# Finishing the last down chunk stream by stream, and norming one stream ahead of the other, at three seams

**Profiler page.** How to read it: one execution, slowest core, us unless ns; L and a number is a source line. 1 busy time by engine, 2 the same in 40 slices (tenths; PEclk the granted TensorE clock), 3 DMA queues, 4 the chain that set the end, 5 groups by cost and what they waited for, 6 DMA issues and landing times.

```text
span 2540.7 us, 38697 instructions
## 1 busy us (share of the span) xinstructions
PE 2451.1 (96%) x14394; PEld 2145.7 (84%) x14394; DVE 1510.3 (59%) x2424; ACT 890.1 (35%) x1088; POOL 417.8 (16%) x381
## 2 busy tenths in 40 slices
PE   6998889999999998999999999999999999999999
PEld 5998879999888887767778888778888789998999
DVE  7666758967887673355487776642222365555444
ACT  4444454454222223432232222232222232244443
POOL 2111532211111013432211110011110101001110
PEclk7999989999999998999999999999999999999999
DMA  8777736854554553121235545422222231134455
GB/s 290 274 266 259 272 125 216 273 188 169 206 197 175 187 174 128 63 74 40 81 133 193 187 171 185 156 83 99 97 80 92 104 132 67 67 117 166 165 175 172
DMA packets 79871, 400.08 MB, mean 157 GB/s; under 512 B 8816, under 2 KB 12912, under 8 KB 54704
## 3 DMA queue, kind: packets, MB, share of 16 engines
q1 hardware_dynamic: 77216, 393.39, 44.8%
q0 software_dynamic: 1056, 3.67, 0.4%
q10 hardware_dynamic: 1520, 1.95, 0.2%
HBM read 396.88 MB, written 2.10 MB: 157 GB/s over the span
## 4 chain that ended last, share of the span: by engine, by line
PE 84%; DVE 7%; ACT 3%; DMA 3%; issue 2%; POOL 0%; ACTq 0%; SPq 0%; DVEq 0%; POOLq 0%
PE pg L1105 24%; PE pg L1106 24%; PE pg L1107 24%; DMA raw<-w_d 2%; PE pg L1164 2%; PE pg L1166 2%; PE pg L1165 2%; DVE Yl L2022 1%; PE px L1800 1%; ACT whi L650 1%; DVE wlo L1869 1%; DVE TMP L2031 1%; ACT whi L655 1%; DMA raw<-w_t 1%; DVE wlo L1874 1%
## 5 line engine op out<-in xcount | busy, mean ns | idle before, releaser
L1105 PE MATMUL pg<-Yh,whi 128*128 128x256 f32 (+1 forms) x2808 | 953.7, 340 | 40.0 <-DVE Yl L2022 26.4
L1106 PE MATMUL pg<-Yl,whi 128*128 128x256 f32 (+1 forms) x2808 | 942.9, 336 | 0.0
L1107 PE MATMUL pg<-Yh,wlo 128*128 128x256 f32 (+1 forms) x2808 | 942.1, 335 | 0.0
L1874 DVE TENSOR_TENSOR wlo<-raw,whi 128x2048 fp32r<-128x2048 f32 (+1 forms) x202 | 416.3, 2061 | 526.2 <-ACT whi L655 525.5
L1105 PEld LDWEIGHTS pg<-Yh,whi 128*128 128x128 f32 x2808 | 540.1, 192 | 107.3 <-issue 23.5
L1107 PEld LDWEIGHTS pg<-Yh,wlo 128*128 128x128 f32 x2808 | 540.3, 192 | 52.7
L1106 PEld LDWEIGHTS pg<-Yl,whi 128*128 128x128 f32 x2808 | 540.7, 193 | 51.5
L655 ACT ACTIVATE whi<-raw 128x2048 fp32r<-128x2048 f32 (+1 forms) x202 | 348.4, 1725 | 570.4 <-PE pg L1107 527.4
L1105 PE MATMUL pg<-Hh,whi 128*128 128x256 f32 (+1 forms) x1056 | 355.9, 337 | 6.7 <-DVE wlo L1874 5.2
L1106 PE MATMUL pg<-Hl,whi 128*128 128x256 f32 (+1 forms) x1056 | 354.5, 336 | 0.0
L1107 PE MATMUL pg<-Hh,wlo 128*128 128x256 f32 (+1 forms) x1056 | 354.5, 336 | 0.0
(11 more groups left out here) (328 smaller groups left out, 2391.1 us busy)
## 6 DMA issues: line engine op xcount, KB each, us to landing
raw<-w_t SPq DMA_DIRECT2D x194, 1024.0 KB, 4.9
ada<-w_ada SPq DMA_DIRECT2D x200, 512.0 KB, 3.6
raw<-w_d SPq DMA_DIRECT2D x96, 704.0 KB, 4.1
ADA<-w_ada SPq DMA_DIRECT2D x16, 512.0 KB, 15.3
NB<-na_bias POOLq DMA_DIRECT2D x8, 256.0 KB, 3.0
X<-x_t ACTq DMA_DIRECT2D x2, 512.0 KB, 17.7
spectrum<-HF POOLq DMA_DIRECT2D x1, 1024.0 KB, 10.4
X<-ctx_t SPq DMA_DIRECT2D x1, 1024.0 KB, 7.5
```

What stands on the lines that cost most here:

```text
L1105: pe.matmul(out, w_hi, y_hi, start=first, stop=False)
L1106: pe.matmul(out, w_hi, y_lo, start=False, stop=False)
L1107: return pe.matmul(out, w_lo, y_hi, start=False, stop=last)
L1874: dve.tensor_tensor(wlo[:, n % 2, 0:size], raw[:, n % 2, 0:size], whi[:, n % 2, 0:size].bitcast(F32), ALU.subtract)\
```

**Old kernel.**

| What | Value |
|---|---|
| time, median of 3 runs | 2538.85 us (2537.08 to 2546.69) |
| profiled execution, its span | 2542.42 us, 2540.7 us |
| TensorE matmuls busy | 2451.1 us, 96% |
| VectorE, ScalarE, GpSimd busy | 59%, 35%, 16% |
| mean granted TensorE clock | 0.976 |
| `wlo` of a block on VectorE (L1874), mean | 2061 ns |
| TensorE waiting for `Yl` of L2022, whole span | 26.4 us in 11 waits |

**Reference program.**

```python
def rms_norm(x, gain):
    return x * lax.rsqrt(jnp.mean(x * x, axis=-1, keepdims=True) + RMS_EPS) * gain
def modulate_2(x, gain, shift, scale):
    return rms_norm(x, gain) * (1 + scale) + shift
def swiglu_2(h, w_in, w_out):           # 1024 -> 2 x 2816 -> 1024
    a, b = jnp.split(h @ w_in, 2, axis=-1)
    return (jax.nn.silu(a) * b) @ w_out
# second_block, i = 0, 1; the same for x_lat and x_ctx, each with its own mod
x = x + 0.5 * mod[2] * swiglu_2(modulate_2(x, norm_gain[i, 0], mod[0], mod[1]), ffn_a_in[i], ffn_a_out[i])
h = modulate_2(x, norm_gain[i, 1], mod[3], mod[4])
o = mixer(h_lat, h_ctx)      # i = 0: attention and long convolution; i = 1: retention
x = x + mod[5] * o
x = x + 0.5 * mod[8] * swiglu_2(modulate_2(x, norm_gain[i, 2], mod[6], mod[7]), ffn_b_in[i], ffn_b_out[i])
```

**Patch.** TensorE now finishes the last chunk in another order: the second half of its contraction is done for stream 0 first, then for stream 1. Between the products of stream 1 stand the norm sums of stream 0 and the spreading of its inverse root. The norm then scales and splits stream 0 of all eight chunks, and then stream 1 behind it. The next phase's first block begins with stream 0. At the second seam its first two blocks run in the order: block 0 stream 0, block 1 stream 0, block 0 stream 1, block 1 stream 1. At the third, block 0 needs stream 0 alone, and stream 1 is normed between the first blocks. The split of the second weight block moves from GpSimd to VectorE, where it stands behind stream 0. Left out below are the counting of semaphores, the stream-1 sums and spreading (two matmuls each), a few shared semaphores, one modulation unit moved in `b1_in`, and in `l0_in` the copy of the first halves, which ScalarE now does ahead of a weight split.

```diff
# ScalarE
+            def lead_norm(name, shift, following):
+
+                r, base, k = NORMS[name]
+                n = BASE[following] + 1
+                act.wait_ge(sem["lead_dve"], lead_dve(name, "added"))
+                act.wait_ge(sem["square_used"], base + 6 + CREDIT)
+                act.activation(SQ[:, 1, 0:256], X[:, 7, 0:256], ACT.Square).then_inc(sem["lead_act"], 1)
+                act.wait_ge(sem["lead_pe"], lead_pe(name, "sums"))
+                act.activation(small[:, 16:18], px[1][:, 0, 0:2], ACT.Sqrt, bias=small[:, 0:1], scale=1.0 / D).then_inc(sem["lead_act"], 1)
+                for c in range(k):
+                    act.wait_ge(sem["lead_dve"], lead_dve(name, "scaled", c))
+                    act.activation(Yh8[:, c, 0:256], TMP[:, c % 2, 0:256], ACT.Identity, bias=shift(c, 0)).then_inc(sem["lead_act"], 1)
+                    if c == 1:
+                        act.wait_ge(sem["dve_evac"], EVAC[LEAD[name]][1] + 8)
+                        act.activation(SQ[:, 1, 256:512], X[:, 7, 256:512], ACT.Square).then_inc(sem["square_ready"], 1)
+                    if c == 3:
+                        act.wait_ge(sem["square_used"], base + k + CREDIT)
+                        act.activation(small[:, 18:20], px[1][:, 1, 0:2], ACT.Sqrt, bias=small[:, 0:1], scale=1.0 / D)\
+                            .then_inc(sem["rms_ready"], 1)
+                    if c >= 4:
+                        if c == 4:
+                            act.wait_ge(sem[f"raw{n % 2}_in"], (n // 2 + 1) * 16)
+                            act.wait_ge(sem["pe_block"], n - 2 + CREDIT + 1)
+                        part = slice(512 * (c - 4), 512 * (c - 3))
+                        ins = act.activation(whi[:, n % 2, part], raw[:, n % 2, part], ACT.Copy)
+                ins.then_inc(sem["hi_ready"], 1)
+
+            def rest_hi(name, shift, chunks):
+
+                for c in chunks:
+                    act.wait_ge(sem["scaled"], NORMS[name][1] + c + 1)
+                    act.activation(Yh8[:, c, 256:512], TMP[:, c % 2, 256:512], ACT.Identity, bias=shift(c, 1)).then_inc(sem["y_hi"], 1)
+
# TensorE
+            def lead_pair(down):
+
+                name = next(m for m in LEAD if LEAD[m] == down)
+                n = BASE[down] + 14
+                pe.wait_ge(sem["dve_evac"], EVAC[down][1] + 6)
+
+                def part(half, kt, stream):
+                    w, cols = slice(P * kt, P * kt + P), slice(256 * stream, 256 * stream + 256)
+                    return three(pg[1][:, stream, cols], whi[:, half, w], wlo[:, half, w], Hh[:, 11 * half + kt, cols], Hl[:, 11 * half + kt, cols],
+                                 half == 0 and kt == 0, half == 1 and kt == 10)
+                pe.wait_ge(sem["lo_ready"], n + CREDIT + 1)
+                for stream in range(2):
+                    for kt in range(11):
+                        last = part(0, kt, stream)
+                last.then_inc(sem["pe_block"], 1)
+                pe.wait_ge(sem["lo_ready"], n + CREDIT + 2)
+                for kt in range(11):
+                    last = part(1, kt, 0)
+                last.then_inc(sem["lead_pe"], 1)
+                for kt in range(11):
+                    if kt == 5:
+                        lead_sums(name)
+                    if kt == 9:
+                        lead_turn(name)
+                    last = part(1, kt, 1)
+                last.then_inc(sem["pe_block"], 1)
+
+            def lead_sums(name):
+
+                r, base, k = NORMS[name]
+                pe.wait_ge(sem["lead_act"], lead_act(name, "square"))
+                pe.wait_ge(sem["square_used"], base + k - 1 + CREDIT)
+                for t in range(4):
+                    pe.matmul(px[1][:, t // 2, t % 2:t % 2 + 1], SUM[:, P * t:P * t + P], ones[:, 0:1], start=(t % 2 == 0), stop=False)
+                for t in range(2):
+                    m = pe.matmul(px[1][:, 0, t:t + 1], SQ[:, 1, P * t:P * t + P], ones[:, 0:1], start=False, stop=(t == 1))
+                m.then_inc(sem["lead_pe"], 1)
+
+            def lead_turn(name):
+
+                pe.wait_ge(sem["lead_dve"], lead_dve(name, "inverse"))
+                for t in range(2):
+                    m = pe.matmul(px[0][:, 0, P * t:P * t + P], small[:, 20 + t:21 + t].broadcast_to([P, P]), ident[:, :], start=True, stop=True)
+                m.then_inc(sem["lead_pe"], 1)
+
...
+            def lead_products(name, u, n, signal):
+
+                def part(kt, half, cols):
+                    w = slice(256 * kt + P * half, 256 * kt + P * half + P)
+                    return three(pg[u][:, half, cols], whi[:, n % 2, w], wlo[:, n % 2, w], Yh8[:, kt, cols], Yl8[:, kt, cols], kt == 0, kt == 7)
+
+                for kt in range(8):
+                    pe.wait_ge(sem["lead_dve"], lead_dve(name, "lo", kt))
+                    part(kt, 0, slice(0, 256))
+                    last = part(kt, 1, slice(0, 256))
+                    if kt == 2:
+                        rest_sums(name)
+                    if kt == 5:
+                        rest_turn(name)
+                if signal:
+                    last.then_inc(sem["pe_block"], 1)
+                return part
+
+            def lead_blocks(name, phase):
+
+                n, ebase = BASE[phase], EVAC[phase][1]
+                first, second, base = slice(0, 256), slice(256, 512), NORMS[name][1]
+                pe.wait_ge(sem["dve_evac"], ebase - 1)
+                pe.wait_ge(sem["lo_ready"], n + CREDIT + 1)
+                part = lead_products(name, 0, n, False)
+                pe.wait_ge(sem["dve_evac"], ebase)
+                pe.wait_ge(sem["lo_ready"], n + CREDIT + 2)
+
+                def other(kt, half, cols):
+                    w = slice(256 * kt + P * half, 256 * kt + P * half + P)
+                    return three(pg[1][:, half, cols], whi[:, 1, w], wlo[:, 1, w], Yh8[:, kt, cols], Yl8[:, kt, cols], kt == 0, kt == 7)
+                for kt in range(8):
+                    for half in range(2):
+                        other(kt, half, first)
+                for kt in range(8):
+                    pe.wait_ge(sem["y_lo"], base + kt + 1)
+                    for half in range(2):
+                        last = part(kt, half, second)
+                last.then_inc(sem["pe_block"], 1)
+                for kt in range(8):
+                    for half in range(2):
+                        last = other(kt, half, second)
+                last.then_inc(sem["pe_block"], 1)
+
...
+                    if name in LEAD.values():
+                        with pe.Fori(0, 3) as j:
+                            four(j)
+                        four(3, (0,))
+                        lead_pair(name)
                         return
...
             def first_halves():
 
+                pe.wait_ge(sem["dve_evac"], evacuated("l0_down1")[1])
                 pe.wait_ge(sem["lo_ready"], base + CREDIT + 1)
+                part = lead_products("l0_1", 0, base, False)
                 for kt in range(8):
                     pe.wait_ge(sem["y_lo"], y_before("l0_1") + kt + 1)
                     for half in range(2):
-                        w = slice(256 * kt + P * half, 256 * kt + P * half + P)
-                        last = three(pg[0][:, half, :], whi[:, base % 2, w], wlo[:, base % 2, w], Yh8[:, kt, :], Yl8[:, kt, :],
-                                     kt == 0, kt == 7)
+                        last = part(kt, half, slice(256, 512))
                         if kt == 7:
                             last.then_inc(sem["mix_half"], 1)
 
...
+                if b == 0:
+                    lead_products("l1_1", u, n, True)
+                    return
+                if b == 4:
+                    pe.wait_ge(sem["y_lo"], y_before("l1_1") + 8)
# VectorE
-                        if u % 2 == 0:
+                        if u % 2 == 0 or (u == 3 and isinstance(j, int) and name in LEAD.values()):
                             return
...
+            def lead_norm(name, gate, gain, shift, following):
+
+                r, base, k = NORMS[name]
+                down = LEAD[name]
+
+                def add(s):
+                    cols = slice(256 * s, 256 * s + 256)
+                    return dve.scalar_tensor_tensor(X[:, 7, cols], pg[1][:, s, cols], gate(s), X[:, 7, cols], ALU.mult, ALU.add)
+
+                def lo(c):
+                    dve.wait_ge(sem["lead_act"], lead_act(name, "hi", c))
+                    dve.scalar_tensor_tensor(Yl8[:, c, 0:256], TMP[:, c % 2, 0:256], shift(c, 0), Yh8[:, c, 0:256].bitcast(F32),
+                                             ALU.add, ALU.subtract).then_inc(sem["lead_dve"], 1)
+                dve.wait_ge(sem["lead_pe"], lead_pe(name, "products"))
+                add(0).then_inc(sem["lead_dve"], 1)
+                dve.wait_ge(sem["lead_act"], lead_act(name, "root"))
+                dve.reciprocal(small[:, 20:22], small[:, 16:18]).then_inc(sem["lead_dve"], 1)
+                dve.wait_ge(sem["lead_pe"], lead_pe(name, "spread"))
```

(133 more changed lines are left out.)

**Estimate beforehand.** TensorE bounds the kernel except at three seams, where the chain from last down product through norm to first low part does. Savings of 12, 6.5 and 4 to 5 make 23 us, less about 3: 2519 us, range 2510 to 2530.

**After the run.** The edit hardly moved the run time (-0.24%).

The changed kernel takes 2535.69 us (median of 20 runs, 2532.8 to 2544.26); the kernel before, in 20 runs beside it, 2542.96 us (2537.08 to 2548.83). The ratio is 0.9976, with a 95% interval of 0.9969 to 0.9984: by this ratio about 6 us or 0.24% less (the medians differ by 7.3 us), where about 20 us were forecast.

What follows compares the result with a forecast made beforehand.

Steps and rivals of the forecast that it cites:

- the 12 forecast: Third seam: the next block starts at 12.5 us behind the last down product instead of 25, 12 us less.
- 0.3 of 6.5: Second seam: 16.8 us of products follow and two blocks end at +29.5 instead of +36 us, 6.5 less.
- 0.3 of 4 to 5: First seam: stream 1 comes at VectorE's pace until +20 instead of +25 us, 4 to 5 less.
- The step that failed: Seams: sums, root and spreading, 6 us of the chain, go under stream 1's products, leaving a gap of about 1 us.
- 25 had been put down: Third seam before the change: eight chunks every 1.69 us, so the first block ends about 25 us behind the down product.
- 12.5 had been: After the change: the second block's low part, 2.06 us on VectorE, makes TensorE wait until about +12.5 us.
- took back about 3 us: Extra small matmuls and semaphore steps take back about 3 us of the 23 us gained at the seams.
- The rival named in the prediction: No gain: VectorE, also carrying the second low part, falls behind at all seams; near 2540 us. Chance within 0.5%: 0.11.
- Its half clock through the separate streams: Part of the no-gain case: TensorE stays at half clock through the separate streams, about 6 us more at each seam.

**Why the prediction was wrong.**

**What came out.** The kernel became faster, as forecast, but by 6 us (ratio 0.9976; 7.3 us by the medians) and not by 20. The third seam gave 9.7 us of the 12 forecast, the second 0.3 of 6.5, the first 0.3 of 4 to 5, each read as the stretch between two fixed VectorE operations around the seam, in one trace before and one after.

**The main cause** is a piece of side work in VectorE's program. At the first two seams the last modulation unit of the down phase (a dot product of `ada` with the condition vector, 2.9 us) stands between the next phase's weight split and the add of stream 0. Before the change it was hidden behind the second stream's share of the products: at the second seam it ended at 1645.76 us, and the down products' result was added from 1646.24, which is 117.4 us behind the halving of the gate in the up phase. The change makes stream 0's result ready some 4 us earlier, but VectorE picks it up only behind the unit, at 1649.39 in its trace, 116.8 us behind the same operation. With the unit moved ahead of the split, into a gap in which VectorE had waited 2.7 us at the second seam, and nothing else altered, the kernel took 2526.0 us (four runs) instead of 2535.7: 17.6 us less than the 2543.7 of the kernel before, run beside it. The first two seams then gave 3.1 and 4.4 us, in the traces 6.9 us more together than without the move. Conversely, 3.6 us of work whose result nobody reads, put in the same place at the third seam cost 5.1 us of its 9.7.

**The step that failed** was the one that put the sums, the root and the spreading of stream 0 under stream 1's products at all three seams, with about 1 us of gap behind them. It was read from the third seam, whose down phase has no modulation units, and carried over to the other two. That step counted the operations of the chain, and not what else stands in the queue of the engine that begins it. The overlap did not come about: TensorE reached the sums 2.9 us too early at the second seam and stood. Counted from the same operation in the up phase, the last down product came 6.2 us later than before at the second seam (117.0 to 123.2 us), and only 1.8 us later at the third. With the unit moved it was 1.9 us at the second seam too. Behind the last down product the second seam did what was forecast: the two blocks ended 35.2 us behind it before and 28.7 after, 6.5 us less. The late down products ate that.

**Why the wait costs TensorE.** The sums stand in the middle of stream 1's products. TensorE came to them 2.9 us (second seam) and 3.8 us (first) before the square was there, and the eighteen products of stream 1 behind them, which needed nothing, waited too. All rows of the traces show the matmuls in program order. By the Trainium skill, "TensorE: Matmul & The Clock Gate", section "The mechanism" on packed matmuls, matmuls are "strict FIFO, no reordering", and its section "Architectural detail" says the same of VectorE and ScalarE; the stop of 2.93 us in front of ready products agrees.

**The clock.** The wait took the granted clock down from 1.00, to 0.60 and 0.71 in the two windows behind it at the first seam and to 0.71 at the second. The stream 1 products then came 0.21 us apart and not 0.11. With the unit moved the clock was 1.00 all through the second seam. From the first sum to the last down product TensorE took 6.8 us at the first seam, 5.5 at the second and 3.9 at the third, where the clock was 1.00. So 3.6 us of added work cost 5.1 us at the third seam, and taking away a 2.9 us wait gave 4.1 at the second. The Trainium skill, "TensorE: Matmul & The Clock Gate", part "The HAM clock gate", has 1.2 GHz as the idle state and 2.4 GHz as the other, with no level between, and a distance of N / 1.2 GHz at the lower one. For 256 columns that is an estimate of 0.213 us, which the 0.21 to 0.22 us here bear out; the window's 0.71 is then a mixture of the two in time. Its warm figure for 512 columns is 0.216 us; the down products here stand 0.233 us apart, and the measurement decides.

**Terms that were off by size.** At the third seam the kernel before began the second block 23.3 us behind the last down product, and 25 had been put down: eight steps of 1.69 us were counted, but the eighth chunk came 1.1 us behind the seventh and its products took 0.8. After, the second block starts 13.5 us behind the same point, where 12.5 had been: 11.7 us behind its own last down product, but the sums and the spreading lie among the products and delay that one by 1.8 us. Hence 9.7 and not 12. For such small matmuls and steps the prediction took back about 3 us in all. With the unit moved, the last down products still came 2.7, 1.9 and 1.8 us later than before at the three seams, 6.4 together.

**What was right.** The chain and not TensorE set the time at the seams; the third seam's first low part follows at once (a wait of 1.0 us); the second block's low part on VectorE makes TensorE wait 2.0 us. Cutting it to a sixteenth left the kernel at 2529.7 us and made the third stretch 2.0 us shorter. So it is the second cost, and at the first seam, where cutting it gave 3.2 us and moving the unit 2.8, perhaps no smaller than the unit; the scatter there is 1.5 us. But its 2 us stood in the forecast sum, and the unit did not, which is why the unit explains the miss. The rival named in the prediction, VectorE falling behind, was right about the engine; it named the new low part and not the old unit. Its half clock through the separate streams did not come about: behind the second seam's last down product the windows show 0.95 and 1.00.

**Open.** The first seam's gain of 0.3 us is below that stretch's scatter of about 1.5 us. Moving the unit brought its last down product 5.9 us sooner, but the stretch became only 2.8 us shorter, and what bounds it behind the seam was not found. The low part was cut but not put back on GpSimd with the rest of the change in place, so what its move to VectorE cost against the old place is not shown. Whether stream 0's sums would do better behind all of stream 1's products was not tried.

**What to carry to other kernels.**

When a result is made ready earlier, read at each seam by itself what else stands in the queue of the engine that picks it up: side work that was hidden before the old, later result now delays the earlier one. A wait put into the middle of another engine's ready work can cost more than its length, because it stops that work and can lower TensorE's clock for what follows: here a wait of 3.6 us cost 5.1, and one of 2.9 us cost 4.1.

**What the runs showed that was not expected.**

Behind a wait of 2.9 us inside a dense stretch of products the clock was lower: 0.71 in the window behind it at the second seam, where with no such wait it was 1.00. And the same wait did not always cost the same: with the second low part cut, the wait at the second seam was again 2.9 us, but the window from 1660 to 1665 us, in which stream 1's products lay, had a clock of 0.61. From the first sum to the last down product it took 6.7 us instead of 5.5, and the stretch gained 0.6 us and not 2.0.
